# Expert 0's gather as rounded part plus remainder in fp32r, with the row factors applied on evacuation

## The chip, the cores and the metric

The kernel runs on one core of one Trainium2 chip. The metric is the device time of one execution in microseconds; lower is better. A timing is the median of several runs of one program. The profile is one further execution, recorded by the hardware profiler.

## The reference, cut to what matters

Two decoder layers over 256 tokens of width 1024 in float32. The second layer ends in a mixture of experts: the router takes two of eight experts for each token.

```python
def moe(hn, w_router, w1, w3, w2):
    t = hn.reshape(B * S, D)                       # hn = rms_norm(h, ffn_norm)
    logits = (t @ w_router).astype(jnp.float32)
    top_v, top_i = lax.top_k(logits, TOP_K)
    top_w = jax.nn.softmax(top_v, axis=-1)
    combine = jnp.sum(jax.nn.one_hot(top_i, N_EXPERTS) * top_w[..., None], axis=1)
    for e in range(N_EXPERTS):
        out = out + combine[:, e:e + 1] * swiglu(t, w1[e], w3[e], w2[e])

def swiglu(x, w1, w3, w2):
    return (jax.nn.silu(x @ w1) * (x @ w3)) @ w2
```

`rms_norm` multiplies each row of h by a row factor 1/sqrt(mean(h^2) + EPS) and each column by a gain. The row factor of a token commutes with a product over the columns, so it may be applied before `x @ w1` or after it.

## The kernel before, in words

**Weights.** All weights come in 1 MB units (128 partitions x 2048 float32) through SyncE's queue into six raw buffers. ScalarE rounds a unit to fp32r (`wh`, line 405) and VectorE forms the remainder (`wl`, line 435), each two units ahead of TensorE. TensorE multiplies three times per pair of blocks: lines 440, 441 and 442 in `product`. All of these have a moving operand of 512 columns in fp32r. `unit_used` frees the split buffers.

**From the mixer to expert 0.** Unit 27 of layer 1 is the last of the output projection. It is done tile by tile (128 tokens each): after tile 0 it gives `tile_done`, after tile 1 `unit_used`. VectorE, which has just formed the remainder of the second expert unit (`split_until(U, 29)`), adds the right half of tile 0 to h (line 1762), forms the gain-scaled rows `xs` of that tile (line 1769, `scaled_tile`), and adds tile 1 (line 1762). TensorE transposes h (line 1002, `residual_T`), forms the router's logits (lines 1277 and 1303) and fills waits with products of ones (`keep_busy`, line 1284). VectorE takes the two best experts (lines 1848 to 1857), TensorE counts each token's place in its expert (lines 1309 and 1311), and VectorE turns the places into a selection matrix `sel` for expert 0 (`rank`, line 1861; `sel`, line 1864). The matrix holds the row factors `rn`, which GpSimd makes as a power of -0.5 (line 571). TensorE then gathers expert 0's tokens: 16 products of 128x128 in float32, `xs` times `sel` (`gather`, line 1329), into banks 6 and 7. ScalarE rounds a bank to `XT_h` (line 916) and VectorE forms `XT_l` as bank less `XT_h` (line 1887). Expert 0's first unit follows. The other experts' tokens go through memory by an indirect DMA of the normalized rows `hn` (line 909) and are not gathered by TensorE.

**Order.** Each engine runs its instructions in the order written. Each waits only on semaphores, and nothing reorders the work of VectorE or ScalarE.

Of the kernel before, what the change touches and what calls it, by code (L numbers as in the profile page):

```python
# [31 lines left out]
P = 128  # L32
SEQ = 256
# [88 lines left out]
def build(nc, x, xT, positions, units_d, zeros_d, cols_d, rows_d, out):  # L122
    ctx = ExitStack()
    with ctx:
# [20 lines left out]
        assert place[0] <= arena_at + 4 * MIX_WORDS  # L145
        place[0] = arena_at + 4 * (2 * FC * P)
        hn = over("hn", TT * D)
        place[0] = arena_at + 4 * (2 * FC * P + 2 * TT * D)
        moe_gT_h = nc.alloc_sbuf_tensor_at("moe_gT_h", [P, FC * P], F32R, offset=arena_at)
        moe_gT_l = nc.alloc_sbuf_tensor_at("moe_gT_l", [P, FC * P], F32R, offset=arena_at + 4 * FC * P)  # L150
# [58 lines left out]
        ssq = sb("ssq", [P, 32])  # L209
        rst = sb("rst", [P, 32])  # L210
        rn = sb("rn", [P, TT])
        mxs = sb("mxs", [P, 2, 8])
        nbs = sb("nbs", [P, 2, 8])
        sms = sb("sms", [P, 2, 8])
# [95 lines left out]
        xf_act = sem("xf_act")  # L310
        xf_dve = sem("xf_dve")
        hg_ready = sem("hg_ready")
        logit = sem("logit")
        lgt_cp = sem("lgt_cp")
        te_in = sem("te_in")
# [4 lines left out]
        table_ready = sem("table_ready")  # L320
        sel_ready = sem("sel_ready")
        sel_tile = sem("sel_tile")
        gat = sem("gat")
        gat_hi = sem("gat_hi")
        gat_lo = sem("gat_lo")
# [323 lines left out]
        def _(act):  # L649
# [43 lines left out]
            def mixers(l):  # L693
# [140 lines left out]
                else:  # L834
                    for r in range(2):
                        h_copy(r)
                    half_squares(0)
                split_until(U, 29)

            def h_copy(r):  # L840

# [3 lines left out]

            def half_squares(half, tiles=range(TT)):

                to = mx(ZQK, 2048).rearrange("p (t n) -> p t n", t=TT)
# [51 lines left out]
            for t in range(TT):  # L900
                act.wait_ge(logit, t + 1)
                nc.scalar.activation(lgT[:, tok[t]], ps[:, 2 * t, 0:P], ACT.Copy).then_inc(lgt_cp, 1)
            half_squares(1, (1,))
            act.wait_ge(rs_ready, 2 * ROOTS)
            for n in range(2):
                act.wait_ge(hg_ready, n + 1)
# [5 lines left out]
            def gathered_hi(base):  # L912

                for n in range(2):
                    act.wait_ge(gat, base + n + 1)
                    nc.scalar.activation(XT_h[:, 4 * n:4 * n + 4, 0:P], ps[:, 6 + n, :].rearrange("p (c n) -> p c n", c=4),
                                         ACT.Copy).then_inc(gat_hi, 1)
# [12 lines left out]
            def sigm(p, U, j0, s):  # L930

                z, _, width, _ = gate_places(s)
                act.wait_ge(unit_used, U.count(j0 + 4 * s + 1))
                act.wait_ge(g_half, pieces_done(p, s) - 1)
                nc.scalar.activation(moe_sgm[:, 0:width], z, ACT.Sigmoid).then_inc(sig_done, 1)  # L935

            def hi(p, s):

# [60 lines left out]
        def _(pe):  # L999
# [312 lines left out]
                .then_inc(ranked, 1)  # L1312
            keep_busy(3)

            def gather(sels):


                routing = isinstance(sels, int)
                of = xs if routing else hn
                if not routing:  # L1320
                    pe.wait_ge(sel_ready, sels)
                for n in range(2):
                    pe.wait_ge(*((hg_ready, n + 1) if routing else (hn_rows, n + 1)))
                    for t in range(TT):
                        if routing:
                            pe.wait_ge(*((sel_ready, 1) if t else (sel_tile, 1)))
                        for a in range(4):
                            at = t * D + (4 * n + a) * P
                            last = nc.tensor.matmul(ps[:, 6 + n, a * P:(a + 1) * P], of[:, at:at + P],  # L1329
                                                    sel[:, t * SEQ:t * SEQ + P], start=t == 0 and a == 0, stop=t == TT - 1 and a == 3)  # L1330
                    last.then_inc(gat, 1)

            def count_tokens():
# [65 lines left out]
            def expert(p, b, U, j0, first, x_ready, next_rows, scatter_at=None):  # L1399

                if first is not None:
                    gather(first)
                for j in range(2 * SLICES):
                    s, k = divmod(j, 4)
                    z1, z3, _, _ = gate_places(s)
                    if k == 0:
                        pe.wait_ge(g_ready, pieces_done(p, s) - 2)
                    if j < 2:
                        pe.wait_ge(x_ready[0], x_ready[1] + j)
                    if s < WIDE:  # L1410
# [24 lines left out]
            gather(1)  # L1435
# [14 lines left out]
        def _(dve):  # L1450
# [111 lines left out]
            def mixers(l):  # L1562
# [194 lines left out]
                if l == 0:  # L1757
                    add_h(1)
                    return
                for t in range(TT):  # L1760
                    dve.wait_ge(*((unit_used, U.count(MIX_UNITS - 1)) if t else (tile_done, 1)))
                    tt(h[:, t, 512:D], ps[:, 2 + t, :], h[:, t, 512:D], ALU.add).then_inc((h_tile, h_half)[t], 1)
                    if t == 0:
                        scaled_tile(0)

            def scaled_tile(t):

                dve.wait_ge(*((h_half, 6) if t else (h_tile, 1)))
                ins = tt(xs3[:, t, 512:D], h[:, t, 512:D], g_moe[:, 512:D], ALU.mult)
                if t:  # L1770
                    ins.then_inc(hg_ready, 1)

            def scaled(half):

# [61 lines left out]
            def select(b, e, places):  # L1836
# [2 lines left out]
                    ins = ts(sel[:, t * SEQ + b * P:t * SEQ + (b + 1) * P], iota, r, None, ALU.is_equal)  # L1839
                ins.then_inc(sel_ready, 1)  # L1840

            dve.wait_ge(xt_tr, 12)
            copy(XT_f[:, 6:8, tok[1]], ps[:, 7, 0:SEQ].rearrange("p (a n) -> p a n", a=2)).then_inc(xf_dve, 1)
            scaled_tile(1)
# [38 lines left out]
            def gathered_lo(base):  # L1883

                for n in range(2):
                    dve.wait_ge(gat_hi, base + n + 1)
                    tt(XT_l[:, 4 * n:4 * n + 4, 0:P], ps[:, 6 + n, :].rearrange("p (c n) -> p c n", c=4),
                       XT_h[:, 4 * n:4 * n + 4, 0:P].bitcast(F32), ALU.subtract).then_inc(gat_lo, 1)
# [33 lines left out]
            def gate(p, s):  # L1922
# [4 lines left out]
                tt(moe_gbuf[:, 0:width], z, moe_sgm[:, 0:width], ALU.mult).then_inc(g_half, 1)  # L1927

            def up(p, U, j0, s):

                _, v, width, _ = gate_places(s)
                dve.wait_ge(unit_used, U.count(j0 + min(4 * s + 3, 2 * SLICES - 1)))
                dve.wait_ge(g_half, pieces_done(p, s))
                tt(moe_gbuf[:, 0:width], v, moe_gbuf[:, 0:width], ALU.mult).then_inc(g_ready, 1)  # L1934

            def lo(p, s):

# [172 lines left out]
```

## Time and profile before

| | us |
|---|---|
| median of 3 runs | 1309.35 (1309.3 to 1309.39) |
| the profiled execution's own time | 1309.33 |
| its span in the profile | 1307.5 |
| TensorE busy | 1299.0 (99%) |
| VectorE busy | 1050.1 (80%) |
| ScalarE busy | 862.8 (66%) |
| GpSimd busy | 79.8 (6%) |

The span runs from the first to the last recorded instruction; the execution's own time holds some 2 us around it. A busy share is an average over the whole program. The change touches one place, about 540 to 552 us after the start, and what ends last in that place is read from the trace there.

### The profile page before, as it was taken

To read this page: it belongs to the slowest core of one execution; us is meant where nothing else is said; L and a number is where in the kernel's file an instruction comes from. 1 tells how busy PE (TensorE), PEld (TensorE's weight loads), DVE (VectorE), ACT (ScalarE), POOL (GpSimd) and SP (SyncE) were. 2 spreads that over 40 slices of the span, in tenths; PEclk is the share of its full clock that TensorE was granted. 3 is DMA by queue.
4 is the path that set the end of the run, shared out by engine and by line. 5 is a ranking of instruction groups with operands and counts; after the bars stand their busy time and mean duration, and the time that the engine had idled before them with its cause. 6 is when DMAs were issued, how large, how long until landed. Compare 5 with 4: busy or idle time off the path is not lost.

```text
span 1307.5 us, 15432 instructions
## 1 busy us (share of the span) xinstructions
PE 1299.0 (99%) x6080; PEld 1072.3 (82%) x6080; DVE 1050.1 (80%) x863; ACT 862.8 (66%) x778; POOL 79.8 (6%) x65
## 2 busy tenths in 40 slices
PE   8999999999999999999999999999999999999998
PEld 7888888888888888888888888888888888888886
DVE  5967765665457577699899899899899998998997
ACT  7576454444354774577777777777777777777774
POOL 0500010000005000100000000000000000000200
PEclk9999999999999999999999999999999999999999
DMA  9654458455544544499999999999999999999993
GB/s 370 264 193 154 168 186 311 181 191 190 195 167 158 191 152 171 171 403 364 377 390 360 412 386 370 387 380 374 409 371 377 389 379 366 393 371 367 414 407 128
DMA packets 56493, 391.88 MB, mean 300 GB/s; under 512 B 6496, under 2 KB 6496, under 8 KB 11360
## 3 DMA queue, kind: packets, MB, share of 16 engines
q1 hardware_dynamic: 52816, 374.84, 74.3%
q0 software_dynamic: 3456, 15.73, 3.2%
q8 instruction: 50, 0.82, 0.3%
q10 hardware_dynamic: 144, 0.26, 0.1%
q14 instruction: 27, 0.22, 0.0%
HBM read 383.99 MB, written 11.01 MB: 302 GB/s over the span
## 4 chain that ended last, share of the span: by engine, by line
PE 95%; DVE 2%; DMA 1%; issue 1%; SPq 1%; ACT 0%; DVEq 0%; ACTq 0%
PE ps L440 30%; PE ps L442 29%; PE ps L441 29%; PE ps L1002 4%; DMA raw<-in_units 1%; DVE wl L435 1%; PE ps L1061 0%; ACT wh L405 0%; DVE h L1956 0%; PE ps L1329 0%; PE ps L1373 0%; PE ps L1284 0%; PE ps L1049 0%; PE ps L1070 0%; PE ps L1081 0%
## 5 line engine op out<-in xcount | busy, mean ns | idle before, releaser
L435 DVE TENSOR_TENSOR wl<-raw,wh 128x2048 fp32r<-128x2048 f32 x350 | 803.2, 2297 | 164.7 <-ACT wh L405 162.9
L405 ACT ACTIVATE wh<-raw 128x2048 fp32r<-128x2048 f32 x350 | 670.7, 1918 | 240.6 <-PE ps L442 236.9
L440 PE MATMUL ps<-wh,XT_h 128*128 128x512 f32 x1216 | 480.3, 395 | 0.9 <-DVE wl L435 0.7
L442 PE MATMUL ps<-wh,XT_l 128*128 128x512 f32 x1216 | 474.2, 390 | 0.0
L441 PE MATMUL ps<-wl,XT_h 128*128 128x512 f32 x1216 | 473.4, 389 | 0.0
L440 PEld LDWEIGHTS ps<-wh,XT_h 128*128 128x128 f32 x1216 | 228.4, 188 | 49.0 <-DVE wl L435 1.6
L442 PEld LDWEIGHTS ps<-wh,XT_l 128*128 128x128 f32 x1216 | 228.2, 188 | 48.5
L441 PEld LDWEIGHTS ps<-wl,XT_h 128*128 128x128 f32 x1216 | 228.5, 188 | 45.4
L440 PE MATMUL ps<-wh,moe_gT_h 128*128 128x512 f32 x352 | 140.0, 398 | 0.2 <-DVE wl L423 0.2
L442 PE MATMUL ps<-wh,moe_gT_l 128*128 128x512 f32 x352 | 137.4, 390 | 0.0
L441 PE MATMUL ps<-wl,moe_gT_h 128*128 128x512 f32 x352 | 137.0, 389 | 0.0
L442 PEld LDWEIGHTS ps<-wh,moe_gT_l 128*128 128x128 f32 x352 | 66.1, 188 | 14.2
L440 PEld LDWEIGHTS ps<-wh,moe_gT_h 128*128 128x128 f32 x352 | 66.1, 188 | 14.1 <-issue 1.3
L441 PEld LDWEIGHTS ps<-wl,moe_gT_h 128*128 128x128 f32 x352 | 66.2, 188 | 13.2 <-issue 0.2
L935 ACT ACTIVATE moe_sgm<-ps 128x512 f32<-128x512 f32 (+1 forms) x48 | 27.1, 564 | 34.9 <-PE ps L442 34.9
L731 ACT ACTIVATE mix<-ps,rn 128x512 f32<-128x512 f32 x40 | 26.1, 688 | 30.8 <-PE ps L442 30.7
L440 PE MATMUL ps<-wh,gT_h 128*128 128x512 f32 x88 | 34.5, 392 | 0.0
L442 PE MATMUL ps<-wh,gT_l 128*128 128x512 f32 x88 | 34.3, 390 | 0.0
L441 PE MATMUL ps<-wl,gT_h 128*128 128x512 f32 x88 | 34.2, 389 | 0.0
L861 ACT ACTIVATE sgm<-ps,rn 128x256 f32<-128x256 f32 x22 | 9.2, 472 | 36.1 <-PE ps L442 36.1
L571 POOL TENSOR_TENSOR rst<-ssq,nhalf 128x4 f32<-128x4 f32 (+2 forms) x8 | 22.2, 2769 | 163.1 <-DVE ssq L1465 163.1
L1934 DVE TENSOR_TENSOR moe_gbuf<-ps,moe_gbuf 128x512 f32<-128x512 f32 (+1 forms) x48 | 30.7, 640 | 0.8
(257 smaller groups left out, 912.3 us busy)
## 6 DMA issues: line engine op xcount, KB each, us to landing
raw<-in_units SPq DMA_DIRECT2D x351, 1024.0 KB, 6.2
x_rows<-in_zeros POOLq DMA_DIRECT2D x8, 512.0 KB, 8.9
y_rows<-xs POOLq DMA_DIRECT2D x7, 512.0 KB, 7.7
raw<-in_units SPq DMA_DIRECT2D x4, 512.0 KB, 7.6
cols<-x_rows POOLq DMA_DIRECT2D x4, 512.0 KB, 5.9
back<-x_rows POOLq DMA_DIRECT2D x3, 512.0 KB, 8.6
h<-in_x SPq DMA_DIRECT2D x1, 1024.0 KB, 12.3
rows<-in_rows SPq DMA_DIRECT2D x1, 896.0 KB, 15.5
```

Of the source, the lines that this page charges most:

```text
L405: nc.scalar.activation(wh[:, U.split_slot(j), :], raw[:, U.raw_slot(j), :], ACT.Copy).then_inc(hi_ready, 1)
L435: nc.vector.tensor_tensor(wl[:, s, :], raw[:, U.raw_slot(j), :], wh[:, s, :].bitcast(F32), ALU.subtract).then_inc(lo_ready, 1)
L440: nc.tensor.matmul(o, xh, bh, start=start, stop=False)
L441: nc.tensor.matmul(o, xh, bl, start=False, stop=False)
L442: return nc.tensor.matmul(o, xl, bh, start=False, stop=stop)
L571: nc.gpsimd.tensor_tensor(to, of, nhalf[:, 0:of.shape[-1]], ALU.pow).then_inc(rs_ready, 1)
L731: ins = nc.scalar.activation(to, acc, ACT.Copy if g < 6 else ACT.Sigmoid, scale=rn[:, t:t + 1])
L861: ins = nc.scalar.activation(sgm[:, (2 * (j % 2) + t) * 256:(2 * (j % 2) + t + 1) * 256], ps[:, 2 * (j % 2) + t, 0:256], ACT.Sigmoid, scal ...
L935: nc.scalar.activation(moe_sgm[:, 0:width], z, ACT.Sigmoid).then_inc(sig_done, 1)
L1002: return nc.tensor.transpose(o, i, ident)
L1934: tt(moe_gbuf[:, 0:width], v, moe_gbuf[:, 0:width], ALU.mult).then_inc(g_ready, 1)
```

## The change

The selection matrix of expert 0 (`sel0`) holds only zeros and ones, in fp32r. The rows `xs` are split into a rounded part `xs_h` and a remainder `xs_l`, both fp32r. The gather multiplies each with `sel0`, 16 products each, into banks of its own: 6 and 7 for the rounded part, 4 and 5 for the remainder. ScalarE copies the one to `XT_h`, VectorE the other to `XT_l`. The row factors, gathered by two products of one column (`rns`), are applied to expert 0's slots where the sigmoid, the gate and the up product are read out of the banks. The left halves (columns 0 to 511 of both tiles) are rounded by ScalarE and the remainder is formed by VectorE, behind the split of the second expert unit. The right half of tile 0 is rounded and split by VectorE, that of tile 1 is rounded by ScalarE and split by VectorE.

```diff
@@ ScalarE, end of mixers(1)
                 split_until(U, 29)
+                if l == 1:
+                    act.wait_ge(hg_ready, 1)
+                    nc.scalar.activation(xs_h[:, :].rearrange("p (t n) -> p t n", t=TT)[:, :, 0:512], xs3[:, :, 0:512],
+                                         ACT.Copy).then_inc(xsh_act, 1)
@@ ScalarE, before hn
             half_squares(1, (1,))
+            act.wait_ge(hg_ready, 2)
+            nc.scalar.activation(xs_h[:, D + 512:2 * D], xs[:, D + 512:2 * D], ACT.Copy).then_inc(xsh_act, 1)
@@ ScalarE, gathered_hi and sigm
                 for n in range(2):
+                    if n == 1 and isinstance(base, int):
+                        act.wait_ge(rns_mm, 1)
+                        nc.scalar.activation(rns, ps[:, 3, 0:1], ACT.Copy).then_inc(rns_ready, 1)
...
+                if isinstance(p, int) and p == 0:
+                    act.wait_ge(rns_ready, 1)
+                    nc.scalar.activation(moe_sgm[:, 0:width], z, ACT.Sigmoid, scale=rns).then_inc(sig_done, 1)
@@ TensorE
+            def gather_parts():
+                for n in range(2):
+                    for k, (of, bank) in enumerate(((xs_h, 6 + n), (xs_l, 4 + n))):
+                        pe.wait_ge(*((xsl_ready, (1, 3)[n]) if k else (xsh_act, n + 1)))
+                        for t in range(TT):
+                            pe.wait_ge(*((sel_ready, 1) if t else (sel_tile, 1)))
+                            for a in range(4):
+                                at = t * D + (4 * n + a) * P
+                                last = nc.tensor.matmul(ps[:, bank, a * P:(a + 1) * P], of[:, at:at + P],
+                                                        sel0[:, tok[t]],
+                                                        start=t == 0 and a == 0, stop=t == TT - 1 and a == 3)
+                        last.then_inc((gat, gat_rest)[k], 1)
+                    if n == 0:
+                        pe.wait_ge(rs_ready, 2 * ROOTS)
+                        for t in range(TT):
+                            last = nc.tensor.matmul(ps[:, 3, 0:1], sel0[:, tok[t]].bitcast(F32), rn[:, t:t + 1],
+                                                    start=t == 0, stop=t == TT - 1)
+                        last.then_inc(rns_mm, 1)
@@ VectorE, end of mixers(1) and the routing
+                dve.wait_ge(xsh_act, 1)
+                half = [v[:, :].rearrange("p (t n) -> p t n", t=TT)[:, :, 0:512] for v in (xs_l, xs, xs_h)]
+                tt(half[0], half[1], half[2].bitcast(F32), ALU.subtract).then_inc(xsl_ready, 1)
                 for t in range(TT):
                     dve.wait_ge(*((unit_used, U.count(MIX_UNITS - 1)) if t else (tile_done, 1)))
...
+            dve.wait_ge(hg_tile, 1)
+            copy(xs_h[:, 512:D], xs[:, 512:D]).then_inc(xsh_dve, 1)
+            remainder(0)
             dve.wait_ge(xt_tr, 12)
...
             link(ts(unrouted[:, :, :], routed[:, :, :], 1024.0, -1024.0, ALU.mult, ALU.add))
+            remainder(1)
             dve.wait_ge(ranked, 1)
...
-            dve.wait_ge(rs_ready, 2 * ROOTS)
             for t in range(TT):
-                ts(sel[:, t * SEQ:t * SEQ + P], iota, rank[:, t, 0:1], rn[:, t:t + 1], ALU.is_equal, ALU.mult)\
+                ts(sel0[:, tok[t]], iota, rank[:, t, 0:1], None, ALU.is_equal)\
                     .then_inc((sel_tile, sel_ready)[t], 1)
@@ VectorE, gathered_lo, gate and up (expert 0)
+                        dve.wait_ge(gat_rest, n + 1)
+                        copy(XT_l[:, 4 * n:4 * n + 4, 0:P], ps[:, 4 + n, :].rearrange("p (c n) -> p c n", c=4))\
...
+                    stt(moe_gbuf[:, 0:width], z, rns, moe_sgm[:, 0:width], ALU.mult, ALU.mult).then_inc(g_half, 1)
...
+                    stt(moe_gbuf[:, 0:width], v, rns, moe_gbuf[:, 0:width], ALU.mult, ALU.mult).then_inc(g_ready, 1)
```

On VectorE, around the last additions to h, this is the order before. Each row has line, operation, output and inputs, shape, and the semaphores waited for; `wl` is the remainder of the second expert unit, and the lines behind it are the two tiles' additions to h and their scaling to `xs`.

```order
L1777 TENSOR_TENSOR xs<-h,rows 128x2x512 [waits h_half]
L435 TENSOR_TENSOR wl<-raw,wh 128x2048 [waits unit_used,hi_ready]
L1762 TENSOR_TENSOR h<-ps,h 128x512 [waits tile_done]
L1769 TENSOR_TENSOR xs<-h,rows 128x512 [waits h_tile]
L1762 TENSOR_TENSOR h<-ps,h 128x512 [waits unit_used]
L1843 COPY XT_f<-ps 128x2x128 [waits xt_tr]
L1769 TENSOR_TENSOR xs<-h,rows 128x512 [waits h_half]
L1848 MAX top<-ps 128x8 [waits logit]
```

And of the change, at the same place (its line numbers are those of the changed program):

```order
L1824 TENSOR_TENSOR xs<-h,rows 128x2x512 [waits h_half]
L446 TENSOR_TENSOR wl<-raw,wh 128x2048 [waits unit_used,hi_ready]
L1803 TENSOR_TENSOR xs_l<-xs,xs_h 128x2x512 [waits xsh_act]
L1806 TENSOR_TENSOR h<-ps,h 128x512 [waits tile_done]
L1818 TENSOR_TENSOR xs<-h,rows 128x512 [waits h_tile]
L1806 TENSOR_TENSOR h<-ps,h 128x512 [waits unit_used]
L1890 CAST xs_h<-xs 128x512 [waits hg_tile]
L1813 TENSOR_TENSOR xs_l<-xs,xs_h 128x512 [waits xsh_dve]
L1893 COPY XT_f<-ps 128x2x128 [waits xt_tr]
L1818 TENSOR_TENSOR xs<-h,rows 128x512 [waits h_half]
L1898 MAX top<-ps 128x8 [waits logit]
```

A subtraction over 1024 columns now stands between the weight remainder and the first addition to h, and a cast and a subtraction over 512 columns stand between the second addition and the copy to `XT_f`.

On TensorE, at the gather, this is the order before; "x3" stands for three like rows, and `sel` and `xs` are the selection matrix and the scaled rows.

```order
L1284 MATMUL ps<-ones 128x128 x3
L1329 MATMUL ps<-sel,xs 128x128 [waits sel_tile,hg_ready]
L1329 MATMUL ps<-sel,xs 128x128 x3
L1329 MATMUL ps<-sel,xs 128x128 [waits sel_ready]
L1329 MATMUL ps<-sel,xs 128x128 x3
L440 MATMUL ps<-wh,XT_h 128x512 [waits lo_ready,gat_lo,g_ready]
```

And of the change (`sel_55` is how the listing prints the name `sel0`), the first of the two halves:

```order
L1349 MATMUL ps<-sel_55,xs_h 128x128 [waits sel_tile,xsh_act]
L1349 MATMUL ps<-sel_55,xs_h 128x128 x3
L1349 MATMUL ps<-sel_55,xs_h 128x128 [waits sel_ready]
L1349 MATMUL ps<-sel_55,xs_l 128x128 [waits sel_tile,xsl_ready]
L1349 MATMUL ps<-sel_55,xs_l 128x128 x3
L1356 MATMUL ps<-rn,sel_55 128x1 [waits rs_ready]
L1356 MATMUL ps<-rn,sel_55 128x1
L451 MATMUL ps<-wh,XT_h 128x512 [waits gat_hi,lo_ready,gat_lo,g_ready]
```

Twice as many gather products stand ahead of the first expert unit, with the two products of one column in their middle, and all 32 still come before that unit.

## Rows read from the trace of the kernel before

**Rows 1.** The page: span, TensorE's busy time, shares of the chain that ended last.

```profile
span 1307.5 us, 15432 instructions
PE 1299.0 (99%) x6080; PEld 1072.3 (82%) x6080; DVE 1050.1 (80%) x863; ACT 862.8 (66%) x778; POOL 79.8 (6%) x65
PE 95%; DVE 2%; DMA 1%; issue 1%; SPq 1%; ACT 0%; DVEq 0%; ACTq 0%
```

**Rows 2.** Windows: length, busy us of PE, PEld, DVE, ACT, POOL, clock, DMA.

```profile
541.60:548.00 6.40, 6.32 (x69) 4.78 (x67) 4.12 (x18) 3.62 (x10) 1.61 (x2) 1.00 0.45 166
...
560.00:642.00 82.00, 82.00 (x380) 67.94 (x379) 77.30 (x63) 62.73 (x44) 0.57 (x2) 1.00 0.97 388
```

**Rows 3.** Waits from 552 us on: total us, times, longest.

```profile
ACT wh L405 <- PE ps L442: 134.5, 195, 1.5
...
PE ps L440 <- DVE wl L423: 0.2, 1, 0.2
```

**Rows 4.** The chain that ended last, 525 to 560 us: start, duration, what.

```profile
532.72 0.87 PE ps L1002 x8
...
538.38 2.29 DVE wl L435
540.67 0.61 DVE h L1762
...
545.58 1.22 PE ps L1284 x10
...
548.05 3.81 PE ps L1329 x32
551.86 0.24 PE ps L440
```

**Rows 5.** Timeline, 534 to 548 us: start, duration, engine, line, idle before in brackets.

```profile
534.25 1.22 DVE L1777 TENSOR_TENSOR xs<-h,rows 128x1024 f32<-128x1024 f32 x1
...
538.38 2.29 DVE L435 TENSOR_TENSOR wl<-raw,wh 128x2048 fp32r<-128x2048 f32 x1 [2.90 <-ACT wh L405]
...
541.30 0.63 ACT L852 ACTIVATE mix<-h 128x512 f32<-128x512 f32 x1 [2.96 <-DVE h L1762]
...
541.91 0.68 DVE L1762 TENSOR_TENSOR h<-ps,h 128x512 f32<-128x512 f32 x1
...
543.70 0.42 DVE L1843 COPY XT_f<-ps 128x256 f32<-128x256 f32 x1 [1.10 <-PE ps L1002]
...
544.37 0.43 PE L1277 MATMUL ps<-XT_f,wr_g 128*32 128x128 f32 x8
...
545.15 0.17 DVE L1848 MAX8 top<-ps 128x8 f32<-128x8 f32 x1 [0.42 <-PE ps L1303]
...
546.60 0.17 DVE L1859 TENSOR_SCALAR unrouted<-routed 128x16 f32<-128x16 f32 x1
...
546.95 2.56 ACT L909 ACTIVATE hn<-xs,rn 128x512 f32<-128x512 f32 x4 [1.21 <-POOL rn L571]
...
547.34 0.17 DVE L1861 TENSOR_TENSOR rank<-ps,unrouted 128x16 f32<-128x16 f32 x1 [0.57 <-PE ps L1311]
547.55 0.60 DVE L1864 TENSOR_SCALAR sel<-cols,rank,rn 128x128 f32<-128x128 f32 x2
```

**Rows 6.** Timeline, behind the first half of the gather.

```profile
550.74 0.69 DVE L1887 TENSOR_TENSOR XT_l<-ps,XT_h 128x512 fp32r<-128x512 f32 x1 [0.60 <-ACT XT_h L916]
```

**Rows 7.** Groups by line and shape: busy us, mean ns of one, idle before.

```profile
L440 PEld LDWEIGHTS ps<-wh,XT_h 128*128 128x128 f32 x1216 | 228.4, 188 | 49.0 <-DVE wl L435 1.6
...
L1002 PEld LDWEIGHTS ps<-cols,mix 128*128 128x128 f32 x104 | 11.9, 141 | 1.6 <-DVE mix L1726 0.6
...
L1329 PEld LDWEIGHTS ps<-sel,xs 128*128 128x128 f32 x32 | 3.6, 192 | 0.2 <-issue 0.2
...
L1656 DVE SCALAR_TENSOR_TENSOR XT_l<-ps,g_subs,XT_h 128x512 fp32r<-128x512 f32 x4 | 2.8, 746 | 3.2 <-ACT XT_h L778 3.2
```

**Rows 8.** Timeline at the start of the program, TensorE.

```profile
1.04 4.21 PE L1264 MATMUL ps<-ones 128*128 128x128 f32 x18 [1.04 <-POOL ones L562]
```

More of the change, by code:

```diff
@@ L147, in build @@
         hn = over("hn", TT * D)
+        xs_h = over("xs_h", TT * D, F32R)
+        sel0 = nc.alloc_sbuf_tensor_at("sel0", [P, TT * P], F32R, offset=place[0])
+        xs_l = nc.alloc_sbuf_tensor_at("xs_l", [P, TT * D], F32R, offset=arena_at + 4 * ZQK)
         place[0] = arena_at + 4 * (2 * FC * P + 2 * TT * D)
@@ L211, in build @@
         rn = sb("rn", [P, TT])
+        rns = ssq[:, 24:25]
         mxs = sb("mxs", [P, 2, 8])
@@ L312, in build @@
         hg_ready = sem("hg_ready")
+        hg_tile = sem("hg_tile")
         logit = sem("logit")
@@ L322, in build @@
         sel_tile = sem("sel_tile")
+        xsh_act = sem("xsh_act")
+        xsh_dve = sem("xsh_dve")
+        xsl_ready = sem("xsl_ready")
+        gat_rest = sem("gat_rest")
+        rns_mm = sem("rns_mm")
+        rns_ready = sem("rns_ready")
         gat = sem("gat")
@@ L846, in half_squares @@
             def half_squares(half, tiles=range(TT)):
-                to = mx(ZQK, 2048).rearrange("p (t n) -> p t n", t=TT)
+                to = hn[:, :].rearrange("p (t n) -> p t n", t=TT)
                 for t in tiles:
@@ L934, in sigm @@
                 act.wait_ge(g_half, pieces_done(p, s) - 1)
-                nc.scalar.activation(moe_sgm[:, 0:width], z, ACT.Sigmoid).then_inc(sig_done, 1)
+                if isinstance(p, int) and p == 0:
+                    act.wait_ge(rns_ready, 1)
+                    nc.scalar.activation(moe_sgm[:, 0:width], z, ACT.Sigmoid, scale=rns).then_inc(sig_done, 1)
+                else:
+                    nc.scalar.activation(moe_sgm[:, 0:width], z, ACT.Sigmoid).then_inc(sig_done, 1)
             def hi(p, s):
@@ L1315, in gather @@
             def gather(sels):
[L1318 to L1321, printed above, removed]
+                pe.wait_ge(sel_ready, sels)
                 for n in range(2):
[L1323 to L1327, printed above, removed]
+                    pe.wait_ge(hn_rows, n + 1)
+                    for a in range(4):
+                        for t in range(TT):
@@ L1328, in gather @@
                             at = t * D + (4 * n + a) * P
-                            last = nc.tensor.matmul(ps[:, 6 + n, a * P:(a + 1) * P], of[:, at:at + P],
-                                                    sel[:, t * SEQ:t * SEQ + P], start=t == 0 and a == 0, stop=t == TT - 1 and a == 3)
+                            last = nc.tensor.matmul(ps[:, 6 + n, a * P:(a + 1) * P], hn[:, at:at + P],
+                                                    sel[:, t * SEQ:t * SEQ + P], start=t == 0, stop=t == TT - 1)
@@ L1409, in expert @@
                         pe.wait_ge(x_ready[0], x_ready[1] + j)
+                        if isinstance(p, int) and p == 0:
+                            pe.wait_ge(gat_hi, j + 1)
                     if s < WIDE:
@@ L1433, in expert @@
                     last_units(p, b, U, j0 + 2 * SLICES, scatter_at)
-            gather(1)
+            gather_parts()
             U = Units(MOE_BASE)
@@ L1764, in mixers, with remainder @@
                         scaled_tile(0)
+            def remainder(t):
+                at = slice(t * D + 512, (t + 1) * D)
+                dve.wait_ge(*((xsh_act, 2) if t else (xsh_dve, 1)))
+                tt(xs_l[:, at], xs[:, at], xs_h[:, at].bitcast(F32), ALU.subtract).then_inc(xsl_ready, 1)
             def scaled_tile(t):
                 dve.wait_ge(*((h_half, 6) if t else (h_tile, 1)))
-                ins = tt(xs3[:, t, 512:D], h[:, t, 512:D], g_moe[:, 512:D], ALU.mult)
-                if t:
-                    ins.then_inc(hg_ready, 1)
+                tt(xs3[:, t, 512:D], h[:, t, 512:D], g_moe[:, 512:D], ALU.mult).then_inc((hg_tile, hg_ready)[t], 1)
             def scaled(half):
@@ L1885, in gathered_lo @@
                 for n in range(2):
+                    if isinstance(base, int):
+                        dve.wait_ge(gat_rest, n + 1)
+                        copy(XT_l[:, 4 * n:4 * n + 4, 0:P], ps[:, 4 + n, :].rearrange("p (c n) -> p c n", c=4))\
+                            .then_inc(gat_lo, 1)
+                        continue
                     dve.wait_ge(gat_hi, base + n + 1)
@@ L1926, in gate @@
                 dve.wait_ge(g_tr, pieces_done(p, s) - 1)
-                tt(moe_gbuf[:, 0:width], z, moe_sgm[:, 0:width], ALU.mult).then_inc(g_half, 1)
+                if isinstance(p, int) and p == 0:
+                    stt(moe_gbuf[:, 0:width], z, rns, moe_sgm[:, 0:width], ALU.mult, ALU.mult).then_inc(g_half, 1)
+                else:
+                    tt(moe_gbuf[:, 0:width], z, moe_sgm[:, 0:width], ALU.mult).then_inc(g_half, 1)
             def up(p, U, j0, s):
@@ L1933, in up @@
                 dve.wait_ge(g_half, pieces_done(p, s))
-                tt(moe_gbuf[:, 0:width], v, moe_gbuf[:, 0:width], ALU.mult).then_inc(g_ready, 1)
+                if isinstance(p, int) and p == 0:
+                    stt(moe_gbuf[:, 0:width], v, rns, moe_gbuf[:, 0:width], ALU.mult, ALU.mult).then_inc(g_ready, 1)
+                else:
+                    tt(moe_gbuf[:, 0:width], v, moe_gbuf[:, 0:width], ALU.mult).then_inc(g_ready, 1)
             def lo(p, s):
```

## The prediction

> **What bounds the kernel now.** The page comes first: TensorE is busy 1299.0 of 1307.5 us, and 95% of the chain that ended last is its work [rows 1]. The reader is to see that what moves the start of expert 0 moves the end, unless something behind it takes the time up. The waits from 552 us on say that nothing does. TensorE has one wait of 0.2 us for VectorE, and ScalarE waits 134.5 us for TensorE to free split buffers [rows 3]. The engines that feed it stand behind it, so a late start of expert 0 is not made up, and an early one is kept.
>
> Then the chain around the change [rows 4]. VectorE's remainder of the second expert unit ends at 540.67, the addition to h follows with no gap, the routing runs to the start of the gather at 548.05, the gather takes 3.81 us, and expert 0's first product follows at 551.86. The reader is to see that from 538.38 to about 542.6 the chain goes through VectorE, and that the gather is wholly on the chain.
>
> Last the timeline of the other engines there [rows 5], for the gaps in which added work could hide. VectorE is idle for 2.90 us ahead of 538.38, for 1.10 ahead of the copy to `XT_f`, for 0.42 ahead of the first maximum and for 0.57 ahead of `rank`. ScalarE is idle for 2.96 ahead of 541.30 and for 1.21 ahead of `hn`.
>
> **Ahead of the additions to h.** The left halves' remainder is one subtraction of 128x1024. Its like, line 1777, takes 1.22 us [rows 5]. It stands behind the weight remainder, so VectorE's 2.90 us gap does not hold it; it begins at 540.6. What it needs from ScalarE is there by then: `wh` was done at 538.38, and rounding 1024 columns must be shorter than the 2.96 us that ScalarE is idle. Queued behind the subtraction are both additions to h, for which TensorE waits with the transposes and logits. Back-to-back instructions start about 0.08 us sooner than their durations say (line 435 starts at 538.38 and lasts 2.29, but the chain's own next piece, line 1762, has 0.61 of a row of 0.68). So I bound the term by 1.14 and 1.22 and take **1.2 us**.
>
> **Behind the additions.** A cast and a subtraction over 512 columns enter the 1.10 us gap ahead of the copy to `XT_f`. The subtraction costs 0.68 by line 1762. The cast has no like: no row shows this engine casting 512 columns within SBUF. By the nearest rows it is at most the 0.68 of a two-input instruction and not under the 0.30 of the 128-column selection (0.60 for two). The pair takes 0.98 to 1.36 us. The copy is then late by 0 to 0.3 us; it ended at 544.12, and TensorE began the products on it at 544.37, a slack of 0.25. The next slack is the 0.42 ahead of the maximum. I take **0**, with 0.1 for the upper bound.
>
> The remainder of tile 1 goes in behind `unrouted`, which ends at 546.77, and fills 0.68 to 547.45, where `rank` used to start at 547.34. That is 0.1 late. `sel0` needs no row factors, but these were there already (ScalarE used them from 546.95, the selection began at 547.55), so dropping that wait gives nothing. TensorE's filler products and issue cover part of the 0.1. I take **0.05 us**, bounds 0 and 0.15. ScalarE's rounding of tile 1 lies in its 1.21 us gap. All additions together put the gather's start 1.25 us later, bounds 1.15 and 1.5.
>
> **The gather itself.** Before: 16 float32 products show as 32 records in 3.81 us, 0.119 us each; each such record has its own weight load. After: 32 fp32r products of 128 columns, again with a weight load each, so again 32 records. No row shows fp32r with under 512 moving columns. Nearest from below are the transposes, one record and one load each: 8 in 0.87 us, 0.109 us. Nearest from above is the fp32r product of 512 columns, 0.24 us. The price depends on whether the weight load or something else sets the pace. The fp32r loads take 188 ns in the trace, the float32 gather's 192, the transposes' 141 [rows 7]. The new products load like the first two, and loads of that kind ran at 0.119 apart. I take 0.114, between 0.109 and 0.119: 32 x 0.114 = 3.65 us. The two products of one column are float32, so two records each, four in all at 0.109 to 0.119: 0.46. The gather takes 4.1 us against 3.81: **+0.3**, bounds 0.12 and 0.48.
>
> The Trainium skill bears on this in "TensorE: Matmul & The Clock Gate", section LDWEIGHTS: a load takes the number of columns over 1.2 GHz, 107 ns for 128, whatever the operand's depth. The transposes' 109 ns agree. By that figure the products would be 3.4 us. The same page excludes the fast weight load for fp32 inputs.
>
> **Evacuation.** The rounded part's bank is full after 8 records, but ScalarE is at `hn` for 2.56 us from 546.95 and comes free about 549.5, 1.45 us behind the gather's start as it was; then it needs some 0.6, a quarter of those four instructions [rows 5]. VectorE came free at 550.14 (0.60 us idle before 550.74) [rows 6] and copies the other bank in some 0.7. Both are done 2.8 us behind the gather's start, while the gather takes 4.1. So the change removes VectorE's wait for `XT_h`, but that wait lay under the gather's second half and costs nothing before or after. Bank 7's evacuation has the 2.75 us of the first unit (12 products at 0.23) as cover; it takes 0.7 us.
>
> **Expert 0.** The gate and up products become three-input instructions with a row factor, 0.746 us by line 1656 where the two-input one takes 0.68: 12 x 0.065 = 0.8 us more VectorE work. VectorE is busy 77.30 of 82.00 us there [rows 2], so 4.7 us cover it. Without that cover it would cost at most 0.8. ScalarE has over 19 us free. The indirect stores and SyncE's queue start a little later and are not waited for. **0.**
>
> **Sum.** 1.2 + 0 + 0.05 + 0.3 = **+1.55 us**. The profiled execution took 1309.33 us, its span 1307.5, and the median of the runs is 1309.35, so the two agree. 1309.35 + 1.55 = 1310.9. With the bounds, 1.15 + 0.12 to 1.5 + 0.48, the likeliest case alone spans 1310.6 to 1311.3. A change of under 0.2%, 2.6 us, is what a measurement of this kernel cannot well tell from none; this lies within it.
>
> **The rivals.**
>
> *Narrow fp32r products run no faster than wide ones.* If a product of 128 columns in fp32r holds the array as long as one of 512 or as the two records of a float32 one, each takes 0.23 to 0.24 us. The gather is then 32 x 0.235 + 0.46 = 8.0 us, 4.2 more than before, and with the 1.25 ahead of it the kernel takes 1314.8: slower by 0.4%. It decides from 0.155 us a product on, where 1.25 + 32 x 0.155 + 0.46 - 3.81 reaches 2.6. For it: no row shows the narrow form. Against it: the array time of 512 columns is 0.23, and the narrow one streams a quarter. Chance 0.14.
>
> *Narrow fp32r products run at their streaming pace.* If loads hide, a product might take 0.06 (a quarter of 0.24) to 0.09 us. The gather would be 2.4 to 3.3 us; but the first unit waits for both banks at 2.8. The gain is 0.5 to 1.0 us, and with 1.25 ahead of it the kernel comes to 1309.6 to 1310.1. For it: a float32 product shows two records, an fp32r one. Against it: the transposes at 0.109. Chance 0.13.
>
> That page of the Trainium skill (Back-to-back issue gap) has 81 ns a product for a sustained stream of loads and products at 128 columns. It would make the 32 take 2.6 us, which is in this case; no row here shows it.
>
> *The clock falls.* TensorE's granted clock is 1.00 in the routing [rows 2], with fillers. The change makes TensorE stand idle 1.2 us longer between the last projection product and the logits and adds no filler. At the program's start 18 like records take 4.21 us, 0.234 each against 0.122 of line 1284 (10 in 1.22) [rows 4, 8]: by its pace that is the level of 1.2 GHz against 2.4. A like stretch would cost 4.21 - 18 x 0.12 = 2.05 us, so the sum is +3.6: 1312.9. For it: the stretch from 541.8 gets longer gaps. Against it: most of 6.4 us stays filled. Chance 0.10.
>
> *The remainder hides after all*, because the weight remainder is not what the additions wait for. Then the start term is 0 and the time about 1309.7. The chain with no gap between the two [rows 4] speaks against it. Chance 0.04.
>
> **How the numbers follow.** The likeliest case has 0.57, the remaining 0.02 are unnamed. Leaving out only the wide-pace case and the unnamed keeps 84 in 100, from 1309.6 to 1312.9; with the uncertainty of these ends I say 1309.5 to 1313.2. Within 0.2%: 0.57 + 0.13 + 0.04 = 0.74, less a little for sizes, 0.73. Slower: 0.14 + 0.10 + 0.01 = 0.25. Faster by over 0.2% would need more than two thirds of the gather gone with nothing added ahead of it: 0.02.
>
> **What would show it.** In the changed profile the remainder over 1024 columns stands between `wl` and the first addition to h, on the chain, for about 1.2 us. The first addition starts at about 541.8 instead of 540.58. The `XT_f` copy has at most 0.1 us of idle time ahead of it. The gather starts at about 549.3. Its 32 records are 0.109 to 0.119 us apart. The granted clock is 1.00 from 541 to 553, and the wait of the first unit for `XT_l` is nil. Wrong would be: records under 0.09 or over 0.15 us apart, a clock under 1.00, or a wait of TensorE for VectorE inside expert 0.

## The result, and the profile after

The changed kernel takes 1310.99 us in the median of 21 runs (1310.63 to 1312.28), the kernel before 1309.47 in the median of 21 (1309.17 to 1310.7): 1.52 us more, a ratio of 1.0012 with a 95% interval of 1.0006 to 1.0017. The forecast was 1310.9, that is +1.55. The interval reaches from +0.8 to +2.2 us, so the medians alone say that the change is slower, and little about how good the forecast's size is. The profiled execution took 1311.25 us with a span of 1309.4, against 1309.33 and 1307.5 before.

The page of the changed kernel shows nothing of where the time went: its shares are those of before [rows 1].

```profile
span 1309.4 us, 15449 instructions
PE 1300.6 (99%) x6084; PEld 1074.2 (82%) x6084; DVE 1053.1 (80%) x867; ACT 864.5 (66%) x781; POOL 83.4 (6%) x65
```

The chain that ended last does, in the stretch that answers to [rows 4]. First the pieces through VectorE (start, duration, what):

```profile
538.47 2.29 DVE wl L446
540.76 1.13 DVE xs_l L1803
541.90 0.61 DVE h L1806
...
542.53 0.69 DVE xs L1818
543.22 0.61 DVE h L1806
```

The remainder of the left halves (line 1803) stands between the weight remainder and the first addition to h, with no gap on either side. It is on the chain for 1.13 us. Then the gather:

```profile
549.29 1.97 PE ps L1349 x16
551.26 0.39 PE ps L1356 x4
551.65 1.84 PE ps L1349 x16
553.50 0.28 PE ps L451
553.78 0.23 PE ps L452
```

Two lots of 16 narrow products, with the four records of the row factors between them. From the gather's start to expert 0's first product it is 4.21 us, where it was 3.81 [rows 4].

The timeline of VectorE shows how the gaps of [rows 5] were filled:

```profile
543.74 0.41 DVE L1890 CAST xs_h<-xs 128x512 fp32r<-128x512 f32 x1
544.19 0.69 DVE L1813 TENSOR_TENSOR xs_l<-xs,xs_h 128x512 fp32r<-128x512 f32 x1
544.93 0.42 DVE L1893 COPY XT_f<-ps 128x256 f32<-128x256 f32 x1
...
546.38 0.17 DVE L1898 MAX8 top<-ps 128x8 f32<-128x8 f32 x1 [0.42 <-PE ps L1327]
...
548.04 0.69 DVE L1813 TENSOR_TENSOR xs_l<-xs,xs_h 128x512 fp32r<-128x512 f32 x1
548.65 0.17 DVE L1912 TENSOR_TENSOR rank<-ps,unrouted 128x16 f32<-128x16 f32 x1
```

The reader is to see that the 1.10 us ahead of the copy to `XT_f` is used up exactly, and that the 0.42 ahead of the maximum is still there, so the cast and the subtraction of tile 0 cost nothing. Ahead of `rank` nothing is idle any more. TensorE's granted clock stayed at its upper level through the longer wait (third column from the end, 1.00):

```profile
541.60:549.20 7.60, 6.57 (x70) 4.84 (x68) 6.84 (x23) 4.40 (x11) 1.61 (x2) 1.00 0.42 140
549.20:553.40 4.20, 4.15 (x38) 4.14 (x38) 2.55 (x16) 2.96 (x7) 2.08 (x3) 1.00 0.06 21
560.00:642.00 82.00, 82.00 (x379) 67.95 (x378) 77.66 (x64) 63.07 (x44) 1.69 (x3) 1.00 0.99 391
```

In the last row VectorE has 0.4 us more to do than in the same window of [rows 2], and TensorE is busy for all of the 82 us in both. The twelve three-input instructions of expert 0 take 0.74 us more in all than their two-input forms did (0.744 to 0.746 us each at 512 columns, against 0.68), near the 0.8 of the prediction.

### The profile page after: what moved, and what is told of

It reads as the page before. It is cut to its first block, busy times and chain, and to the rows that moved or that the text cites. A ratio compares the mean times of both kernels' runs of the same rounds, so it can differ in the third digit from the quotient of the medians.

```text
span 1309.4 us, 15449 instructions
## 1 busy us (share of the span) xinstructions
PE 1300.6 (99%) x6084; PEld 1074.2 (82%) x6084; DVE 1053.1 (80%) x867; ACT 864.5 (66%) x781; POOL 83.4 (6%) x65
## 4 chain that ended last, share of the span: by engine, by line
PE 94%; DVE 2%; DMA 1%; issue 1%; SPq 1%; ACT 0%; DVEq 0%; ACTq 0%
PE ps L451 30%; PE ps L453 29%; PE ps L452 29%; PE ps L1026 4%; DMA raw<-in_units 1%; DVE wl L446 1%; PE ps L1085 0%; ACT wh L416 0%; DVE h L2017 0%; PE ps L1349 0%; PE ps L1412 0%; PE ps L1308 0%; PE ps L1073 0%; PE ps L1095 0%; PE ps L1094 0%
## 5 line engine op out<-in xcount | busy, mean ns | idle before, releaser
L959 ACT ACTIVATE moe_sgm<-ps 128x512 f32<-128x512 f32 (+1 forms) x42 | 23.6, 563 | 30.5 <-PE ps L453 30.5
L2001 DVE TENSOR_TENSOR moe_gT_l<-ps,moe_gT_h 128x512 fp32r<-128x512 f32 (+1 forms) x48 | 30.6, 638 | 0.0
```

The costliest lines, as they stand in the source:

```text
L2001: tt(moe_gT3[1][:, chunks, :], ps[:, 4 + s % 2, 0:width].rearrange("p (a n) -> p a n", n=P), moe_gT3[0][:, chunks, :].bitcast(F32), ALU.su ...
```

## The experiments

The change does two things at two places of the path: it puts work on VectorE ahead of the additions to h, and it makes the gather longer. My theory was that these two terms, 1.15 us and 0.4 to 0.5 us, are all of it. The rivals put the whole delay into the one or the other, or into evacuation and expert 0. Each kernel below was timed in alternation with the kernel before, 11 or 12 runs of it against 17 to 33, except the pace measurement, which is one execution. The interval of a ratio is about 0.1% to either side, as wide as the differences, so no time alone is taken as proof of a term: each is read against the profile. For that I use one stretch of the chain, from the start of the last product of projection unit 26 (536.10 in the kernel before) to the start of expert 0's second product (552.09), cut at the gather's start (548.05).

**All the splits, the gather of before.**

Against the change (the evacuation and the gates of expert 0 are those of before too):

```diff
-                    for k, (of, bank) in enumerate(((xs_h, 6 + n), (xs_l, 4 + n))):
...
+                    pe.wait_ge(hg_ready, n + 1)
+                    for t in range(TT):
+                        pe.wait_ge(*((sel_ready, 1) if t else (sel_tile, 1)))
+                        for a in range(4):
+                            at = t * D + (4 * n + a) * P
+                            last = nc.tensor.matmul(ps[:, 6 + n, a * P:(a + 1) * P], xs[:, at:at + P],
+                                                    sel[:, t * SEQ:t * SEQ + P], start=t == 0 and a == 0, stop=t == TT - 1 and a == 3)
```

> The kernel before, with its float32 gather, its selection matrix and its gates, plus all the roundings and remainders of xs that the change makes (they are formed and not used). Theory (two separate terms: 1.15 us because the left halves' remainder stands on VectorE ahead of the additions to h, 0.4 to 0.5 us because 32 narrow products and the two of one column take longer than 16 float32 ones): the gather starts 1.15 to 1.25 us later, lasts as before, and the time is 1.1 to 1.3 us over the kernel before. Rival A (the whole 1.5 us arises ahead of the gather, in all the added work of VectorE and ScalarE together): 1.5 us over. Rival B (it arises in the gather, the evacuation and expert 0): within 0.3 us of the kernel before.

It took 1310.74 us against 1309.59: +1.15, ratio 1.0009 (1.0 to 1.0018). The chain has the subtraction again, here line 1790 with 1.14 us, and a gather as long as before:

```profile
538.62 2.29 DVE wl L446
540.91 1.14 DVE xs_l L1790
542.04 0.61 DVE h L1793
...
549.50 3.81 PE ps L1343 x32
```

The splits without the new gather give the first term and not the rest, so rivals A and B both fall: each puts the delay in one place. Here the gather starts some 0.06 us later still than in the change, the `issue` piece ahead of it being 0.11 us instead of 0.05.

**Left halves split early, by ScalarE and VectorE.**

The pieces are those of the change; they leave their places behind `split_until` (the removed lines are not shown). `half` holds the left halves of `xs_l`, `xs` and `xs_h`.

```diff
@@ ScalarE
                     half_squares(0)
+                    act.wait_ge(hg_ready, 1)
+                    nc.scalar.activation(xs_h[:, :].rearrange("p (t n) -> p t n", t=TT)[:, :, 0:512], xs3[:, :, 0:512],
+                                         ACT.Copy).then_inc(xsh_act, 1)
                 split_until(U, 29)
@@ VectorE
                     scaled(0)
+                    dve.wait_ge(xsh_act, 1)
+                    tt(half[0], half[1], half[2].bitcast(F32), ALU.subtract).then_inc(xsl_ready, 1)
                 split_until(U, 29)
```

> The change, with the rounding and the remainder of the left halves put ahead of the split of the second expert unit on ScalarE and VectorE, so that the subtraction lies in VectorE's 2.9 us of idle time. Theory: VectorE's 1.2 us leave the path; ScalarE's rounding may make the split some 0.1 us later, so the gather starts 0 to 0.2 us later than before the change, and the time is 0.4 to 0.7 us over the kernel before. Rival A (the delay comes from the other inserted pieces too, the cast and the two remainders of 512 columns): still 1.2 us or more over. Rival B (all in the gather and behind): 1.5 us over, no change against the change.

1310.03 against 1309.59: +0.44, ratio 1.0002 (0.9993 to 1.0011). From the last product of unit 26 to the gather it is 11.98 us, against 11.95 before and 13.09 in the change. In this kernel the chain runs through ScalarE there, so the product's start is taken from its row in the timeline. Rival A falls: the cast and the two narrow remainders are still there and cost 0.03 us together. Rival B falls too.

**Left halves rounded and split by VectorE alone.** ScalarE's rounding of the left halves and the subtraction behind `split_until` are gone (not shown).

```diff
@@ VectorE
                     scaled(0)
+                    dve.wait_ge(hg_ready, 1)
...
+                    copy(half[2], half[1]).then_inc(xsh_left, 1)
+                    dve.wait_ge(xsh_left, 1)
+                    tt(half[0], half[1], half[2].bitcast(F32), ALU.subtract).then_inc(xsl_ready, 1)
                 split_until(U, 29)
```

> The change, with the left halves both rounded and split by VectorE, straight behind their scaling and ahead of the split of the second expert unit; ScalarE rounds only the right half of tile 1. Theory (the account so far: a cast of 1024 columns some 0.8 us and the subtraction 1.2 us fit into VectorE's 2.9 us gap, so nothing stands ahead of the additions to h; the gather keeps its 0.45 us): 0.3 to 0.5 us over the kernel before, the gather's start within 0.15 us of before, 1.0 to 1.2 under the change. Rival (the change holds another cost behind the gather, in evacuation or in expert 0's gates): 0.7 us or more over the kernel before.

1309.89 against 1309.60: +0.29, ratio 1.0003 (0.9994 to 1.0012), at the low edge of the 0.3 to 0.5 expected; by the chain it is +0.45. The cast took 0.69 us and not 0.8. Both pieces lie in the idle time that [rows 5] showed ahead of the weight remainder, and 0.92 us of it is left:

```profile
534.39 1.22 DVE L1823 TENSOR_TENSOR xs<-h,rows 128x1024 f32<-128x1024 f32 x1
535.65 0.69 DVE L1796 CAST xs_h<-xs 128x1024 fp32r<-128x1024 f32 x1
536.38 1.23 DVE L1798 TENSOR_TENSOR xs_l<-xs,xs_h 128x1024 fp32r<-128x1024 f32 x1
538.52 2.29 DVE L447 TENSOR_TENSOR wl<-raw,wh 128x2048 fp32r<-128x2048 f32 x1 [0.92 <-ACT wh L417]
540.73 0.68 DVE L1805 TENSOR_TENSOR h<-ps,h 128x512 f32<-128x512 f32 x1
```

Of the complete forms of the change that were tried this is the fastest, and it does not beat the kernel before.

**Without the row factors' products.**

```diff
-                    if n == 0:
-                        pe.wait_ge(rs_ready, 2 * ROOTS)
-                        for t in range(TT):
-                            last = nc.tensor.matmul(ps[:, 3, 0:1], sel0[:, tok[t]].bitcast(F32), rn[:, t:t + 1],
-                                                    start=t == 0, stop=t == TT - 1)
-                        last.then_inc(rns_mm, 1)
...
-                        act.wait_ge(rns_mm, 1)
```

> The change without the two products of one column; the row factors of expert 0's slots are what lay in ssq, so they are left out. Theory (TensorE's time adds up along the gather): four records of 0.10 us leave the path, 0.4 us under the change. Rival (they lie in a wait of TensorE's, or ScalarE's copy of the factors sets the pace): no difference to the change.

This kernel leaves out the row factors of expert 0. 1310.72 against 1309.59: +1.13, which is 0.39 less than the change's +1.52, so the rival falls; ratio 1.0007 (0.9998 to 1.0016). The 32 narrow products alone now take what 16 float32 ones took, 3.76 us against 3.81 [rows 4]:

```profile
549.52 3.76 PE ps L1348 x32
553.28 0.29 PE ps L451
```

**Both: left halves in the gap, no row factors.** The edit is the sum of the last two.

> As the kernel before it, and without the two products of one column; the row factors of expert 0's slots are left out. Theory: TensorE then makes 32 records in the gather, as before the change, at nearly the same pace (0.110 to 0.114 us), so the halved passes of the narrow products give nothing back: within 0.15 us of the kernel before. Rival (fp32r products are in truth faster and only the two products of one column hide it): 0.4 us or more under the kernel before.

1309.59 against 1309.60: -0.01, ratio 0.9998 (0.9989 to 1.0007). By the chain the difference is +0.01. With both terms taken away it is gone, although the copies out of the banks and the three-input instructions of expert 0 are still there: nothing of it arises in them, and the rounded products give nothing back.

**The rounded part alone.** The 16 products of the remainder are left out.

```diff
-                    for k, (of, bank) in enumerate(((xs_h, 6 + n), (xs_l, 4 + n))):
+                    for k, (of, bank) in enumerate(((xs_h, 6 + n),)):
```

`XT_l` is formed as bank less `XT_h`, as before.

> The change without the 16 products of the remainder: XT_l is formed as bank less XT_h, as before, so the remainder of xs is left out of expert 0's input. Theory (each narrow product takes its own 0.11 us on the path until the evacuation takes over): the products end some 2.2 us behind the start of the gather instead of 4.0; the first unit then waits for XT_l, which ends about 2.7 to 2.9 us behind the start; the time is 1.1 to 1.3 us under the change, 0.2 to 0.4 over the kernel before. Rival C (the gather's length does not matter, the first unit is held by the evacuation anyway): no difference to the change.

1309.91 against 1309.59: +0.32, 1.2 under the change; ratio 1.0003 (0.9994 to 1.0012). Rival C falls. The products end earlier, and then the first unit waits for the evacuation, which shows as `issue` on the chain:

```profile
549.39 1.08 PE ps L1349 x8
550.47 0.39 PE ps L1356 x4
550.86 0.95 PE ps L1349 x8
551.81 0.35 issue
552.16 0.47 PE ps L451
```

VectorE's timeline of the same kernel has the piece that it waits for:

```profile
551.36 0.69 DVE L1937 TENSOR_TENSOR XT_l<-ps,XT_h 128x512 fp32r<-128x512 f32 x1
```

It ends at 552.05, 2.66 us behind the gather's start, a little under the 2.7 to 2.9 expected. So half the products give back 1.2 us and not 1.8: this is the second bound of the place, which the prediction put at 2.8.

**The pace of narrow products by itself.** 24 products of each width at TensorE's end, each with another stationary block than the one before it. The float32 products have the matrix of ones as both operands, so their block is the same each time; the trace shows it loaded for every record all the same (48 loads).

```diff
+            for i in range(24):
+                nc.tensor.matmul(ps[:, 1, 0:128], XT_h[:, i % 8, tok[0]], wh[:, 0, 0:128], start=True, stop=True)
...
```

> The kernel before, with 24 further fp32r products each of 512, 384, 256, 128 and 64 moving columns on TensorE at its end, every one with another 128x128 block as its stationary operand, then 24 float32 products of 128 columns; their results are not used. Theory (the load of the stationary block sets the pace of narrow products): 0.227 us at 512 and about 0.17 at 384 (columns at 2.4 GHz and a little), then a floor: 0.115 to 0.12 at 256, 0.107 to 0.115 at 128 and the same at 64. Rival D (narrow fp32r products have a pace of their own, as the float32 ones): 0.227 at 512 and no less than 0.2 at 128. Rival E (they stream): 0.06 to 0.08 at 128 and less at 64.

The chain of this kernel has one piece for each width, 512, 384, 256, 128 and 64 columns, and then the float32 products of 128 columns, two records each:

```profile
1305.14 7.38 PE ps L1448 x24
1312.52 4.18 PE ps L1450 x24
1316.70 2.87 PE ps L1452 x24
1319.57 2.63 PE ps L1454 x24
1322.21 2.65 PE ps L1456 x24
1324.86 5.44 PE ps L1458 x48
```

Divided by 24: 0.174 us at 384, 0.120 at 256, 0.110 at 128 and 0.110 at 64 columns. Below 256 the width no longer matters. A float32 product of 128 columns takes 0.227, which is two records of 0.113. So rivals D and E both fall. There is a floor of 0.11 us per record, and each record comes with one load of a 128x128 stationary block: fp32r has one per product, float32 two. The granted clock was 1.00 over these rows from 1312.5 on. The first row is no measure of 512 columns: the granted clock averaged 0.66 between 1305 and 1310 (below), so the 0.227 expected there was not tested.

That the load makes the floor, and not some other fixed cost of a record, was not varied here. One row of the kernel before bears on it: eight products of the logits (line 1277) have 128 moving columns too, but a stationary block of 32 columns, and take 0.36 to 0.43 us on the chain, at most 0.054 each [rows 5]. So neither 128 moving columns nor the record as such costs 0.11. These products stand in separate quarters of the array and may overlap, so the row supports the load and does not prove it.

**The left halves' remainder on GpSimd.**

```diff
@@ VectorE
-                dve.wait_ge(xsh_act, 1)
...
-                tt(half[0], half[1], half[2].bitcast(F32), ALU.subtract).then_inc(xsl_ready, 1)
@@ GpSimd
+                    pool.wait_ge(xsh_act, 1)
...
+                    nc.gpsimd.tensor_tensor(half[0], half[1], half[2].bitcast(F32), ALU.subtract).then_inc(xsl_pool, 1)
                 root(rn[:, :], ssq[:, 0:TT])
```

> The change, with the left halves' remainder formed by GpSimd, behind ScalarE's rounding and ahead of its last power of -0.5. Theory: GpSimd takes about 2.4 us for 1024 columns, from about 539.5 to 542 us, and needs nothing later than that; VectorE's 1.2 us leave the path; 0.4 to 0.6 us over the kernel before, 1.0 to 1.1 under the change. Rival (GpSimd slows VectorE while both read and write SBUF, so the weight remainder and the additions to h take longer): 0.5 us or more of the gain is lost, and VectorE's durations between 539 and 542 are longer than 2.29, 0.68 and 0.69.

1311.45 against 1309.63: +1.82, ratio 1.0024 (1.0011 to 1.0037). Ten of its twelve runs took 1311.15 to 1311.66 us and two took 1319.05 and 1319.17; no trace of those two was kept, and why they are longer is open. The theory's gain did not come. By the chain this kernel is 0.34 us slower than the change. The rival is right that VectorE is slowed, by more than the 0.5 us that it asked for, but of the instructions that it named only one was slowed. GpSimd's and VectorE's timelines of this kernel:

```profile
539.40 3.55 POOL L612 TENSOR_TENSOR xs_l<-xs,xs_h 128x1024 fp32r<-128x1024 f32 x1 [43.44 <-ACT xs_h L857]
```

```profile
538.40 2.29 DVE L447 TENSOR_TENSOR wl<-raw,wh 128x2048 fp32r<-128x2048 f32 x1 [2.90 <-ACT wh L417]
540.61 0.68 DVE L1808 TENSOR_TENSOR h<-ps,h 128x512 f32<-128x512 f32 x1
541.33 2.16 DVE L1820 TENSOR_TENSOR xs<-h,rows 128x512 f32<-128x512 f32 x1
543.41 0.68 DVE L1808 TENSOR_TENSOR h<-ps,h 128x512 f32<-128x512 f32 x1
```

The weight remainder and both additions to h kept their 2.29 and 0.68 us. The piece `xs<-h,rows` took 2.16 us instead of 0.69, and it stands between the two additions. The 1.2 us that left VectorE came back as 1.47 us more in one instruction.

**The account.** From the chain of each kernel (and the one timeline row named above), in us; "ahead" is from the last product of unit 26 to the gather, "gather" from its start to expert 0's second product:

| kernel | ahead | gather | sum less before | median less before |
|---|---|---|---|---|
| before | 11.95 | 4.04 | | |
| the change | 13.09 | 4.49 | +1.59 | +1.52 |
| splits only | 13.15 | 4.03 | +1.19 | +1.15 |
| left halves early | 11.98 | 4.49 | +0.48 | +0.44 |
| left halves in the gap | 11.96 | 4.48 | +0.45 | +0.29 |
| no row factors | 13.09 | 4.05 | +1.15 | +1.13 |
| gap, no row factors | 11.96 | 4.04 | +0.01 | -0.01 |
| rounded part alone | 13.09 | 3.23 | +0.33 | +0.32 |
| left halves on GpSimd | 13.43 | 4.49 | +1.93 | +1.82 |

But for the last two rows, "ahead" is 11.95 to 11.98 with the left halves' subtraction out of the way and 13.09 to 13.15 with it, and "gather" is 4.03 to 4.05 without the row factors' products and 4.48 or 4.49 with them. The medians follow the sum within 0.16 us.

## Why the prediction was right, point by point

- **TensorE bounds, and a late start of expert 0 is kept to the end.** Shown: in eight kernels the time differs by what the stretch differs by.
- **The left halves' remainder on the path, 1.2 us.** Shown. Moving it into the gap in two ways takes 1.11 and 1.13 us off the stretch, and all the splits alone put 1.20 on it; its piece on the chain is 1.13. That is at the lower bound of 1.14 that I gave, and I took 1.2.
- **Cast and subtraction behind the additions, 0.** Shown. The cast took 0.41 us, between my bounds of 0.30 and 0.68, and the copy to `XT_f` was not late.
- **Tile 1's remainder ahead of `rank`, 0.05.** With the left halves out of the way 0.01 to 0.03 us are left for all the narrow splits together.
- **The gather, +0.3.** This term was too small: it was 0.40 by the chain and 0.45 start to start. What I had wrong is the price of the old records. I took 0.119 us, which is 3.81/32, but the 3.81 holds the tail of the last product; from 548.05 to the row of expert 0's first product it is 0.111:

```profile
551.61 0.48 PE L440 MATMUL ps<-wh,XT_h 128*128 128x512 f32 x1
```

The new records, read the same way in the kernel without the row factors (549.52 to 553.12), are 0.112 apart, and I had 0.114. So I had the 32 products 0.16 us shorter than the 16 old ones, where the stretch has them 0.01 longer. The whole of the term is the row factors' four records: 0.39 us on the chain, 0.44 in the stretch and 0.39 and 0.30 in the medians of the two pairs with and without them, against 0.46 in the sum.
- **The sum.** That +1.55 came so close to +1.52 is partly luck. All that stands ahead of the gather was 1.14 us where I had 1.25, the gather was 0.45 where I had 0.3, and the two errors cancel to within 0.04 us. The measurement could not have told them apart: only the chain does.
- **Evacuation and expert 0, nothing.** Shown by the kernel without both terms. The three-input instructions took 0.744 to 0.746 us, as expected.
- **The rivals.** Narrow products at the wide pace, and at the streaming pace, both fell by the pace measurement. (The pace from which the first would count for more than 0.2% is 0.147 us by its own sum, not 0.155; with 0.110 measured nothing hangs on it.) The granted clock was 1.00 in the routing. The remainder did not hide: the chain of the changed kernel has it. The rule of the Trainium skill that I set beside the sum ("TensorE: Matmul & The Clock Gate", LDWEIGHTS: 107 ns for 128 columns) agrees with the floor of 0.110. The 81 ns a product of the same page of the Trainium skill (Back-to-back issue gap) do not appear in fp32r: the shortest here are the 0.110 of 128 and 64 columns.

The trap of this change is the count of passes. A float32 product shows two records where an fp32r one shows one, so splitting a float32 operand into two fp32r parts looks even at worst and like a gain at best. With 128 moving columns both ways are 32 records, each with its own load of a stationary block, at 0.11 us each, and those are what is paid for.

## What to carry to other kernels

Price a narrow product by its stationary loads, not by columns or by products. Here, with a 128x128 stationary block for each record, fp32r products of 128 and of 64 columns cost the same 0.110 us, and two of them replaced one float32 product without gain or loss. Each extra product costs its loads as well: the two float32 products of one column have four, and took 0.39 us. Work inserted on an engine costs by its place in that engine's order, not by its sum: the same 1.2 us subtraction was free ahead of an instruction that waited for something else, and fully paid behind it. Before moving it to an idle engine, look for what the two engines may share: here the move cost 0.34 us more than leaving the work where it was.

## What the runs showed of the hardware

**VectorE and GpSimd, each with two inputs in SBUF, did not run side by side.** In the GpSimd kernel, line 612 on GpSimd began at 539.40, in the middle of VectorE's `wl`, and took 3.55 us, where a like instruction (line 604 of the change) took this:

```profile
L604 POOL TENSOR_TENSOR mix<-mix 128x1024 f32<-128x1024 f32 x2 | 4.8, 2394 | 20.4 <-ACT mix L742 20.4
```

The surplus is 1.16 us, and `wl`, which has two inputs in SBUF and kept its 2.29 us, ended 1.29 us after 539.40. VectorE's next instruction, with one input in PSUM, ran beside line 612 at its usual 0.68. The one after that, with both inputs in SBUF, began at 541.33 and ended at 543.49, 0.54 after GpSimd's end at 542.95; alone it takes 0.69. The timing fits that whichever of the two began second stood still until the first had ended; no run here varies it. The Trainium skill states such a lock ("SBUF — State Buffer", Who interferes with whom): a VectorE instruction with two SBUF inputs contends with a GpSimd instruction that reads SBUF, and the one that comes second is fully blocked. The trace agrees, with 1.16 us lost by GpSimd and 1.47 by VectorE.

**The granted clock fell behind an idle stretch of 1.94 us.** In the pace kernel TensorE was busy without a gap up to the end of the last scatter at 1303.19, stood idle for 1.94 us, and ran the 512-column products from 1305.14 on at 0.31 us each, where such products take 0.23 in the rest of the kernel. These are the windows (the clock is the third column from the end):

```profile
1303.20:1305.10 1.90, 0.00 (x0) 0.00 (x0) 0.75 (x1) 0.00 (x0) 0.00 (x0) 1.00 0.90 332
1305.00:1310.00 5.00, 4.86 (x14) 3.86 (x15) 0.00 (x0) 0.00 (x0) 0.00 (x0) 0.66 0.25 93
1306.00:1309.00 3.00, 3.00 (x9) 2.32 (x8) 0.00 (x0) 0.00 (x0) 0.00 (x0) 0.50 0.09 31
1310.00:1315.00 5.00, 5.00 (x27) 4.53 (x27) 0.00 (x0) 0.00 (x0) 0.00 (x0) 1.00 0.01 3
```

The clock was still 1.00 while the engine stood idle and 0.50, its lower level of 1.2 GHz, from 1306 to 1309, when it was busy again. In the changed kernel's routing TensorE waits 0.78 and 0.25 us for the additions to h, with products and fillers behind them, and the clock stayed at 1.00. How far the routing is from such a fall was not tried.
